# Interleaving of projection and SSM stages, batched silus and a fifth weight slot in a hybrid decoder layer on eight cores

## The diff under test

U and G become one stage UG: a chunk of u, then a chunk of the GLU, eight times. In tiles 1 to 4 GT and SO become one stage GS: four gate chunks, two SSM chunks, four times; B follows. In tile 0 GT and SO stay apart. The normalised convolution goes to its own f32 buffer NRM, laid over X4B, and the eight silus stand together in `do_silu`; TMP is gone. Of the taps, the four that two time steps share are one matmul of 110 columns instead of two of 55. HB is copied on POOL at the end of the scan. WSL has five slots, and the fourth x4 chunk is loaded ahead too. The finished tile's stores move wholly into GS, the entry pieces into B and W.

```diff
+NSLOT = 5
-    WSL = K.sb("WSL", [128, 4, 4096], BF16)
+    WSL = K.sb("WSL", [128, NSLOT, 4096], BF16)
-        "U": [("in", 0, 0), ("in", 0, 1)],
-        "G": [("in", 0, 2), ("in", 0, 4), ("in", 0, 3), ("in", 0, 5)],
+        "UG": [("in", 0, k) for k in (0, 2, 4, 1, 3, 5)],
+        "GS": [("in", 0, 8), ("kw", 0, 0), ("cs", 0, 0), ("in", 0, 9), ("cs", 0, 1),
+               ("in", 0, 6), ("kw", 0, 1), ("cs", 0, 2), ("in", 0, 7), ("cs", 0, 3)],
-            PE_ORDER += [(t + 1, st) for st in ("G", "U", "SI")]
+            PE_ORDER += [(t + 1, st) for st in ("UG", "SI")]
-            PE_ORDER += [(t + 1, st) for st in ("C", "GT", "B", "SO")]
+            PE_ORDER += [(t + 1, st) for st in ("C", "GS", "B")]
         def slot_free(self, j):
-            return j < 4 or (j - 4) in self.rel
+            return j < NSLOT or (j - NSLOT) in self.rel
-            self.pump(idx + 2)
+            self.pump(idx + NSLOT - 2)
+    def do_u_glu(T):
+        for hh in range(2):
+            slU, evU = WS.load(("in", 0, hh))
+            slA, evA = WS.load(("in", 0, 2 + hh))
+            slB, evB = WS.load(("in", 0, 4 + hh))
+            for c in range(4 * hh, 4 * hh + 4):
+                e_mm = u_chunk(T, c, slU)
...
+                hook()
+                e_mm = glu_chunk(T, c, slA, slB)
...
+                hook()
-        T.x4_ahead = 2 if T.isS else 3
+        T.x4_ahead = 2 if T.isS else 4
+    def do_silu(T):
+        for c in range(8):
+            ACT.wait(T.ev["cn"][c])
+            e = ACT.mark(ACT.raw.activation(out=CVN[:, c, 0:T.NT], in_=NRM[:, c, 0:T.NT], func=AF.Silu,
...
+    def do_gates_ssm_out(T):
+        for d in range(4):
+            gate_unit(T, d)
+            if d == 0:
+                ssm_out_begin(T)
+            ssm_out_chunk(T, 2 * d)
+            ssm_out_chunk(T, 2 * d + 1)
+        for v in range(TC):
+            for qq in range(4):
+                if v < 4:
+                    out = PS[op, b, 0:NT].rearrange("p (h v k) -> p h v k", h=2, v=4)[:, :, v, :]
+                    rhs = X4N[:, 4 * j + qq, 0:NH].rearrange("p (k h) -> p h k", h=2)
+        POOL.raw.tensor_copy(out=HB[:, :, :, pk0 + 1:NK], in_=XH[:, :, :, pk0:NK - 1])
-        hb_ev = DVE.mark(DVE.raw.tensor_copy(out=HB[:, :, :, pk0 + 1:NK], in_=XH[:, :, :, pk0:NK - 1]))
-            bg.extend(outp[:6])
+            bg.extend(out_pieces(T)[:2])
+            bg.append(lambda: do_silu(N))
+            bg.extend(out_pieces(T)[2:])
-            do_gates(N)
+            do_gates_ssm_out(N)
```

More of the change, by code:

```diff
@@ L302, in build @@
     stg_sem = [DmaSem(K, "stg0"), DmaSem(K, "stg1")]
-    w_sem = [DmaSem(K, f"w{i}") for i in range(4)]
-    wb_sem = [DmaSem(K, f"wb{i}") for i in range(4)]
+    w_sem = [DmaSem(K, f"w{i}") for i in range(NSLOT)]
+    wb_sem = [DmaSem(K, f"wb{i}") for i in range(NSLOT)]
     gl_sem = [DmaSem(K, f"gl{i}") for i in range(8)]
@@ new lines, in do_conv_norm @@
+        e = DVE.mark(DVE.raw.tensor_tensor(out=NRM[:, c, 0:NT], in0=NRM[:, c, 0:NT], in1=PS[:, bN, 0:NT],
+                                           op=ALU.add))
+        T.ev.setdefault("cn", []).append(e)
+        if c == 7:
+            T.ev["cv_read"] = e
+            BK.release(bR, e)
+            BK.release(bN, e)
+    def do_silu(T):
+        T.ev["cvn"] = []
+        for c in range(8):
+            ACT.wait(T.ev["cn"][c])
+            e = ACT.mark(ACT.raw.activation(out=CVN[:, c, 0:T.NT], in_=NRM[:, c, 0:T.NT], func=AF.Silu,
+                                            scale=V("conv_ln_g", c), bias=V("conv_ln_b", c)))
+            T.ev["cvn"].append(e)
+        for i in range(4):
+            x4_free[i] = e
@@ new lines, in evac_gate, with f, gate_unit @@
+    def evac_gate(T, dst, lst, boff):
+        def f(oc, b, e_mm):
+            ACT.wait(e_mm)
+            e = ACT.mark(ACT.raw.activation(out=dst[:, oc, :], in_=PS[:, b, 0:T.NT], func=AF.Sigmoid,
+                                            bias=V("b_in", boff + oc), scale=1.0))
+            BK.release(b, e)
+            lst.append(e)
+        return f
+    def gate_unit(T, d):
+        if d == 0:
+            T.ev["ga"], T.ev["gb"] = [], []
+        dst, lst, boff, blk = (T.GB, T.ev["gb"], 32, 8) if d < 2 else (T.GA, T.ev["ga"], 24, 6)
+        proj_unit(T, ("in", 0, blk + d % 2), lambda kc: XB[:, kc, 0:T.NT], 8, evac_gate(T, dst, lst, boff), None,
+                  oc0=4 * (d % 2))
@@ L1279, in do_bout @@
+    def do_gates(T):
+        for d in range(4):
+            gate_unit(T, d)
+    def do_gates_ssm_out(T):
+        for d in range(4):
+            gate_unit(T, d)
+            if d == 0:
+                ssm_out_begin(T)
+            ssm_out_chunk(T, 2 * d)
+            ssm_out_chunk(T, 2 * d + 1)
     def do_bout(T):
```

310 lines of the change are left out of this document (135 added, 175 removed).

## The program it belongs to

```python
x = layer_norm(x)                                   # entry
proj = x @ w_in + b_in                              # u | GLU halves | gate_a | gate_b
y, h = s5_scan(u, ...)                              # 64 groups, complex state, D*u added
z = gelu(y); za = z * sigmoid(z @ w_glu + b_glu)    # branch A
pa = za @ w_a_out
glu = cg[:, :W] * sigmoid(cg[:, W:])                # branch B
cv = silu(layer_norm(causal_depthwise_conv(glu)))
pb = cv @ w_b_out + b_b_out
x = layer_norm(ALPHA*x + (sigmoid(gate_a)*pa + sigmoid(gate_b)*pb) @ w_o + b_o)
x = layer_norm(ALPHA*x + square(relu(x @ w_ff1)) @ w_ff2)
```

## Baseline

| what | us |
|---|---|
| median of 3 runs | 2267.22 (2266.86 to 2315.72) |
| profiled execution | 2272.25 |
| its span, core 2 | 2270.9 |
| spans of the 8 cores | 2242.2 to 2270.9 |
| PE busy | 1492.1 (66%) |
| ACT busy | 843.9 (37%) |
| DVE busy | 781.1 (34%) |
| POOL busy | 457.7 (20%) |

### One profiled run, no edit

The page is one execution under the profiler, slowest core; times in us unless marked ns, Lnnn a source line. Parts: engine busy times, 40 slices in busy tenths (PEclk is TensorE's granted clock), DMA queues, the critical chain, the costliest instruction groups (busy, mean ns, idle before and its releaser), DMA issues.

```text
span 2270.9 us, 45923 instructions; the slowest of 8 cores (2242.2 to 2270.9 us)
## 1 busy us (share of the span) xinstructions
PE 1492.1 (66%) x18122; PEld 860.5 (38%) x18122; DVE 781.1 (34%) x1439; ACT 843.9 (37%) x1290; POOL 457.7 (20%) x1154
## 2 busy tenths in 40 slices
...
GB/s 57 117 194 179 243 186 151 111 247 214 109 225 258 266 260 135 119 187 130 195 183 191 116 154 128 207 180 189 120 176 189 162 209 174 146 121 193 63 168 50
DMA packets 98303, 380.42 MB, mean 168 GB/s; under 512 B 19487, under 2 KB 51423, under 8 KB 59533
## 3 DMA queue, kind: packets, MB, share of 16 engines
...
## 4 chain that ended last, share of the span: by engine, by line
PE 38%; DMA 19%; DVE 13%; ACT 12%; issue 12%; SPq 3%; POOL 2%; DVEq 0%; ACTq 0%; POOLq 0%
PE PS L934 25%; DMA STG<-wall 11%; PE PS L963 5%; DMA X4B<-gsc 2%; ACT L1266 2%; ACT WSL L483 2%; PE PS L1168 2%; ACT L1251 2%; DMA yp<-STG 2%; DVE LNA L1232 2%; PE PS L1327 1%; PE PS L1320 1%; DVE MX L1395 1%; DVE TMP L1391 1%; DMA WSL<-wsc 1%
## 5 line engine op out<-in xcount | busy, mean ns | idle before, releaser
L934 PE MATMUL PS<-MX,WSL 128*128 128x440 bf16 (+1 forms) x1600 | 333.1, 370 | 79.0 <-ACT G L1460 25.5
L934 PE MATMUL PS<-G,WSL 128*128 128x440 bf16 (+1 forms) x1280 | 246.6, 356 | 26.3 <-ACT G L1460 19.6
L934 PEld LDWEIGHTS PS<-MX,WSL 128*128 128x128 bf16 x1600 | 162.1, 102 | 242.7 <-issue 121.0
L1460 ACT ACTIVATE G<-PS,VECS 128x440 bf16<-128x440 f32 (+1 forms) x160 | 97.5, 624 | 240.3 <-PE PS L934 240.3
L934 PE MATMUL PS<-XB,WSL 128*128 128x440 bf16 (+1 forms) x640 | 153.6, 402 | 46.5 <-ACT G L1266 46.5
L934 PEld LDWEIGHTS PS<-G,WSL 128*128 128x128 bf16 x1280 | 127.0, 100 | 145.3 <-issue 37.9
L963 PE MATMUL PS<-XB,WSL 128*32 128x110 bf16 (+1 forms) x5120 | 136.9, 280 | 48.1 <-issue 42.6
L483 ACT ACTIVATE WSL<-STG 128x2048 bf16<-128x2048 f32 x34 | 64.9, 1909 | 272.3 <-DMA STG<-wall 272.3
L963 PEld LDWEIGHTS PS<-XB,WSL 128*32 128x32 bf16 x5120 | 127.1, 116 | 58.0 <-issue 57.7
L1464 DVE TENSOR_TENSOR G<-G 128x440 bf16<-128x440 bf16 (+1 forms) x160 | 62.1, 388 | 209.3 <-ACT G L1460 206.5
L1168 PE MATMUL PS<-X4B,WSL 128*32 128x440 bf16 (+1 forms) x1280 | 86.7, 416 | 67.9 <-DMA X4B<-gsc 58.3
...
## 6 DMA issues: line engine op xcount, KB each, us to landing
WSL<-wsc SPq DMA_DIRECT2D x136, 1024.0 KB, 5.6
STG<-wall SPq DMA_DIRECT2D x68, 1024.0 KB, 8.9
wsc<-WSL SPq DMA_DIRECT2D x34, 1024.0 KB, 4.8
WSL<-winsc SPq DMA_DIRECT2D x20, 1024.0 KB, 5.6
WSL<-cssc SPq DMA_DIRECT2D x20, 1024.0 KB, 6.6
X4B<-gsc SPq DMA_DIRECT2D x128, 117.0 KB, 8.2
WSL<-cwsc SPq DMA_DIRECT2D x10, 1024.0 KB, 5.7
WSL<-kwsc SPq DMA_DIRECT2D x10, 1024.0 KB, 6.7
```

The source lines that it names most:

```text
L934: ins = MM(PS[:, b, 0:NT], lhsT=wm[:, kc, o4 * 128:(o4 + 1) * 128], rhs=rhs_fn(kc0 + kc), start=(start0 and kc == 0), stop=(stop_last and ...
L1460: e = ACT.mark(ACT.raw.activation(out=T.HDN[:, ol, :], in_=PS[:, b, 0:NT], func=AF.Relu, bias=V("b_ff1", oc), scale=1.0))
```

## Measured

The kernel now needs 7.2% less time.

| | median us | ratio to before, 95% interval |
|---|---|---|
| before | 2272.62 | |
| after | 2108.42 | 0.9285 (0.9263 to 0.9306) |

These medians, and those of the table of experiments, are over all runs of a kernel, while the ratios and intervals leave out runs in a slower state (one of the four of before, one each of e3 and e6, two each of e11 and e12), without which the medians are 2267.22 for before, 2141.2 for e3, 2139.3 for e6, 2049.6 for e11 and 1985.4 for e12.

The account below looks back on a forecast made before the run. PE was held up by waits for code in U and SO and for ACT's sigmoids in GT, at a lowered clock. Terms -158 - 44 + 8 - 11 - 21 = -226 from 2272.25, median 5 lower: 2041 us; own range 2000 to 2085, wider 1985 to 2130.

Parts of the forecast that it names:

- UG and GS: Tiles 1 to 4: UG 59 us a tile, -44 in all; GS 54 us a tile, with B and W -158 in all.
- the term of 54.8 / 9.1 = 6.0 us of cover for each block of code: UG: 6.0 us of PE work per block of code, more than the usual 5.4 us fetch, less than the bad 7.0.
- Taps: SSM chunks: merging taps gains PE nothing, between -0.1 and +0.1 us a chunk; 32 of 224 instructions a chunk go.
- Switches of shape: PE changing some 20 times more per tile between 32-column and 128-column matmuls: 0 to 3 us a tile, taken as 0.
- Tile 0: G and U -6 us, GT -9, SO -6, sum -21; f32 units of W to F start at the same points.
- My own sign of being wrong: The prediction would be wrong if tile 1's UG started later than its G and U did.
- SI: SI's last two units wait for slots held by UG: +2 us a tile, bounds 0 to 6, +8 in all.
- B and W: All entry pieces in B and W: 33 us a tile, bounds 25.4 and 38.6; tile 4, without them, 26.
- A: Rival: issue gaps in U and SO stay, none of 10.0 + 13.4 us comes back; 62 us more, 2103; chance 0.16.
- B: Rival: GS bound by its ten weight units landing in turn, 70 us a tile; 64 us more, 2105; chance 0.15.
- Rival C: UG and GS hold three of five slots, starving weights; slower than before, 2361 at 20 us of landing; chance 0.03.

Follow-up runs that it names:

- e3: Kernel after with GS apart again: gates first, then B, then the SSM output; 2143.03 us, ratio 0.9405 to before.
- e6: Kernel after with 48 tap matmuls of 55 columns a chunk again, instead of 16 of 110 and 16 of 55; 2139.52 us, ratio 0.9391.
- e11: e8 with the entry-piece order of e2; 2050.69 us, ratio 0.9035 to before.
- e12: e11 with the GS of e10, and the next unit's f32 loads issued ahead of the write-back of the unit just cast; 1989.74 us, ratio 0.8751.
- e4: Kernel after with UG apart again: all GLU chunks, then all u chunks; 2113.35 us, ratio 0.9306 to before.
- e5: Kernel after with each silu again right behind its normalisation, among the sigmoids and gelus; 2221.28 us, ratio 0.9804 to before.
- e1: Kernel after with f32 weight units of tile 0 and its F cast at most two units ahead of use, not three; 2087.53 us, ratio 0.9185.
- e8: e1 with the third and fourth unit of SI's input map moved behind F's first and second unit; 2055.22 us, ratio 0.9046.
- e2: Kernel after with entry pieces reordered: third and fourth subtile loaded four hooks ahead of normalisation, not one; 2107.68 us, ratio 0.9265.
- e7: Kernel after with four weight slots instead of five, f32 casts thereby two units ahead; 2145.69 us, ratio 0.9445 to before.
- e10: e8 with one SSM chunk behind every two gate chunks in GS, instead of two behind every four; 2047.70 us, ratio 0.9042.

## Looking back

### Why the prediction was right and where it was wrong

*UG and GS: right in size.* 233.7 for 236 and 208.6 for 216. UG's issue wait is 0.0 where under 4 was named, 12 table loads stand in GS, its clock of 0.90 is at the edge of what was named, the scan's HB copy ran at 1163.4 for 3.1 us with the first SSM chunk at 1189.0, F stayed at 99.6. By its own sign the term of 54.8 / 9.1 = 6.0 us of cover for each block of code is borne out; e4 brings the wait back. The rule of the Trainium skill (Runtime: NRT & Kernel Launch, Instruction fetch mechanics) that dispatch hides this agrees with the trace of the interleaved order and not with that of 1024 small matmuls in a row, where 8.0 us of issue show in e4. But the gain of UG is not one of the whole: by e4, SI and F give it back. And the split of GS's gain was not foreseen: I saw it as alternating; e3 and e5 show that the silus in one go are most of it (113 us when taken back alone) and alternating some 28. The two don't add up with the rest, since taking one thing back also changes what the others meet. I counted seven table loads, 9 us; the relay of DVE, ACT and PE around each silu, and the clock that fell with it, were the larger price.

*Taps: right for PE, wrong for the whole.* I put the 16 matmuls a chunk at zero on PE, which e6 shows (0.55 and 0.52 us), and the code of it into the blocks counted; taking the merge back costs 14 us in GS, 12.8 of them issue. My argument against the Trainium skill's 60 cycles a matmul (TensorEngine Tiling (Array Packing), Instruction Overhead) was wrong, though. The taps go by turns to four 32-column groups of the array (`tile_position`) and overlap, 256 of a mean of 212 ns in 4.4 us busy, so the 28 cycles are a rate of several at once and don't speak against 60 cycles for one. Nor does e6: if 55 columns cost as much as 60 and each group works through its quarter, an estimate by that page of the Trainium skill is 0.02 us a chunk between the two loops, where 0.03 were measured. Where the matmuls of 55 columns take the whole array, in SI, one starts 25 ns at the least and 29 in the median behind the other, and 25 ns are 60 cycles at 2.4 GHz: there the trace agrees.

*Switches of shape: put at nothing, and not nothing.* From the ends of one transpose group and the start of the taps behind it I read that a change between 128-column and 32-column matmuls costs nothing. The starts of single matmuls show otherwise. In after a 128-column matmul of 440 tokens starts 186 ns behind another; a 32-column one starts 279 ns behind it, the least and the median of 30 in UG and GS. Behind a transpose it is 202 ns instead of 109, and behind another kind of transpose 149 instead of 56. So the change costs 93 ns. UG of tile 2 has 15 changes, counted in both directions, where G and U had 2; GS to W have 12 as before. If the way back costs as much, an estimate for the 13 more is 1.2 us a tile, inside my bounds of 0 to 3.

*Tile 0: the step that failed.* "The f32 units of W to F come as before, one by one, and start at the same points." They do: a link of F is 12.85 us (12.58 before), and the load of F's first unit starts at 621.9 (623.0 before, medians of the cores). But the fifth slot let `pump` cast three units ahead, and each cast is a wait for a load in ACT's and DVE's streams, in front of evacuations. I had named this for UG (five casts instead of four) and forgot it where the chain sets the pace. It cost tile 0 and its F 31 us (e1 against after at the end of F: 814.6 and 845.9), of which 23 are left at the end of tile 1's C (845.9 and 868.7). The terms that I named in tile 0 came: UG -3, the gates with their silus from C's end to B's start -9, SO -14, 27 in all where I had 21. What I had at nothing without a reason took them back: C is 66.8 us long (55.4 before; 55.3 in e1), its longest wait on the profiled core one of 39.0 for X4B<-gsc (27.3; 27.8), and W 65.2 (46.1; 49.7). With the distance mended tile 0 gains 14. My own sign of being wrong, tile 1's UG starting later than its G and U did, came too: 560.5 against 553.8.

*SI: mis-sized.* +13.8 instead of +8. That is 3.5 a tile, inside the bounds of 0 to 6, though the wait itself is 5.6 to 7.1; the value of 2 was too low. e8 shows that nothing forced it.

*B and W: mis-sized.* 137.2 instead of 125. The reason given (a normalisation right behind its load) is only a part, by e2 about 5 of the 12; in the rest PE waits for DVE's normalisation with the load far ahead, and why that is late wasn't followed. I took 33 a tile from bounds of 25.4 and 38.6; it is 37 to 38.

*The rivals.* The time of 2108 is that of A (2103) and B (2105), and neither happened: issue is gone from UG and less by four tenths from GT to W (58.5 us over four tiles before, 34.8 after, on the two profiled cores), and GS waited at most 2.4 us a tile for weights. The measured time lies outside the forecast's own 2000 to 2085. The range was wider to take A and B in, so that it holds the measured time is in part luck: what filled it, casts ahead of evacuations in tile 0, was no rival. Rival C, starved slots, is what e7 shows at four slots. Its sum has a slip: with a unit every half landing time, units late by 2.9 us mean landing near 18 us, not 15.

What stays open: in e12 the last part of tile 0's F still takes 159.0 us where that of the others takes 83.3, and its transfers fill the DMA engines; a stream with less to move was not tried on that kernel. GS of e10 now waits for its cssc units, which wasn't followed. HB on POOL and the fourth x4 chunk were not taken back by themselves: PE's wait for HB, 25.4 us over the four tiles before, is gone, but what C gained by its chunk isn't shown.
